# Four modulation tiles of each layer move beside the mixers, and key rows move into the expert search

**Profile.** How to read it: one execution, slowest core, us unless ns; L and a number is a source line. 1 busy time by engine, 2 the same in 40 slices (tenths; PEclk the granted TensorE clock), 3 DMA queues, 4 the chain that set the end, 5 groups by cost and what they waited for, 6 DMA issues and landing times. The chain is left out here.

```text
span 3604.6 us, 41907 instructions
## 1 busy us (share of the span) xinstructions
PE 2832.5 (79%) x15588; PEld 2202.7 (61%) x15588; DVE 2466.2 (68%) x3846; ACT 1025.4 (28%) x1461; POOL 969.9 (27%) x1028
## 2 busy tenths in 40 slices
PE   5888779947399657888779822555699999999999
PEld 4767358526287226687268420111598898997797
DVE  3656876687877787645976788788655655657654
ACT  2533220010200013533110010011344554545653
POOL 0000034464544461000054567777200000000000
PEclk8989779979699878988689955777899999999999
DMA  6664799999999995653999999999554455554253
GB/s 245 215 245 153 312 383 423 422 401 408 347 391 422 405 375 208 234 188 110 395 368 422 419 399 420 420 397 394 220 186 164 152 187 175 167 178 137 74 184 128
DMA packets 225445, 1033.96 MB, mean 287 GB/s; under 512 B 29256, under 2 KB 32408, under 8 KB 167192
## 3 DMA queue, kind: packets, MB, share of 16 engines
q0 software_dynamic: 147456, 536.94, 37.4%
q1 hardware_dynamic: 77848, 495.17, 37.2%
HBM read 1030.96 MB, written 1.05 MB: 286 GB/s over the span
## 5 line engine op out<-in xcount | busy, mean ns | idle before, releaser
L276 DVE TENSOR_TENSOR w_lo<-raw,w_hi 128x1024 fp32r<-128x1024 f32 (+1 forms) x460 | 551.3, 1205 | 526.3 <-ACT w_hi L263 525.6
L2015 POOL DMA_INDIRECT arena_layer<-in_peer_u,arena_layer x512 | 481.3, 940 | 1289.5 <-DVE arena_layer L1927 818.9
L2081 DVE CUSTOM_DVE_ANT_0 arena_layer<-arena_layer,ps 128x1024 f32<-128x1024 f32 x512 | 605.8, 1219 | 146.4 <-DMA arena_layer<-in_peer_u,arena_layer 140.5
L699 PE MATMUL ps<-hT_hi,w_hi 128*128 128x256 f32 x2240 | 641.7, 286 | 38.2 <-PEq L1200 16.4
L263 ACT ACTIVATE w_hi<-raw 128x1024 fp32r<-128x1024 f32 (+1 forms) x460 | 478.7, 1044 | 671.2 <-PE ps L699 669.7
L2077 DVE SCALAR_TENSOR_TENSOR ps<-arena_layer,ps 128x1024 f32<-128x1024 f32 x428 | 551.6, 1289 | 144.1 <-DMA arena_layer<-in_peer_v,arena_layer 118.8
L699 PE MATMUL ps<-hT_lo,w_hi 128*128 128x256 f32 x2240 | 640.2, 286 | 0.0
L699 PE MATMUL ps<-hT_hi,w_lo 128*128 128x256 f32 x2240 | 639.8, 286 | 0.0
L699 PE MATMUL ps<-parts_context,raw 128*128 128x256 f32 x2496 | 549.3, 384 | 51.1 <-PEq L923 51.1
L2015 POOL DMA_INDIRECT arena_layer<-in_peer_v,arena_layer x512 | 488.4, 954 | 288.6 <-DVE ps L2077 171.8
L699 PEld LDWEIGHTS ps<-parts_context,raw 128*128 128x128 f32 x2496 | 480.7, 193 | 119.7 <-issue 52.6
(11 more groups left out here) (389 smaller groups left out, 2803.6 us busy)
## 6 DMA issues: line engine op xcount, KB each, us to landing
raw<-in_ffn_w_gu SPq DMA_DIRECT2D x154, 1024.0 KB
raw<-in_w_mod SPq DMA_DIRECT2D x72, 1024.0 KB
raw<-in_ffn_w_down SPq DMA_DIRECT2D x70, 1024.0 KB
raw<-in_w_ada SPq DMA_DIRECT2D x48, 1024.0 KB
raw<-in_w_in SPq DMA_DIRECT2D x44, 1024.0 KB
raw<-in_conv_w_in SPq DMA_DIRECT2D x24, 1024.0 KB
raw<-in_w_o SPq DMA_DIRECT2D x8, 1024.0 KB
raw<-in_w_pq SPq DMA_DIRECT2D x8, 1024.0 KB
```

The source lines that it names most:

```text
L276: dve.tensor_tensor(self.lo[:, k, 0:n], self.raw_part(g, t, parity, k // 2, g.starts(t, k), g.starts(t, k + 1)), self.hi[:, k, 0:n].bitcas ...
L699: mm = pe.matmul(out_, stay, move, start=start and n == 0, stop=stop and n == len(combos) - 1, skip_group_check=True)
L2015: gp.indirect_dma_start(self.grow[:, slot % GR, :], None, self.tables[slot // half_way], bass.IndirectOffsetOnAxis(ap=self.index[:, k:k + ...
L2081: dve.tensor_tensor_reduce(row, row, self.tile, 1.0, 0.0, ALU.mult, ALU.add, cell).then_inc(row_used.sem, 1)
```

**Starting point.**

| | before |
|---|---|
| median of 3 runs | 3612.64 us (3602.43 to 3623.0) |
| profiled execution | 3606.51 us, span 3604.6 us |
| TensorE busy | 2832.5 us (79%) |
| VectorE busy | 2466.2 us (68%) |
| ScalarE busy | 1025.4 us (28%) |
| GpSimd busy | 969.9 us (27%) |
| read from memory | 1030.96 MB, 286 GB/s over the span |
| mean granted clock of TensorE | 0.878 |

**Reference program.**

```python
# first block, layer l
mod = silu(c) @ w_ada[l] + b_ada[l]
...
oa = hgrn2_chunkwise(...); ob = stick_breaking_attention(...)      # the mixers
...
# expert layer: 8 heads, the 16 best of 128 x 128 key pairs for each token
v1, i1 = lax.top_k(s1, 16); v2, i2 = lax.top_k(s2, 16)
top, pos = lax.top_k(v1[..., :, None] + v2[..., None, :], 16)
act = gelu(einsum('btd,bthkd->bthk', h, peer_u[idx]))              # key rows: dot products
y = einsum('bthk,bthkd->btd', gates * act, peer_v[idx])            # value rows
# second block, layer i
mx = (silu(c) @ w_mod[i] + b_mod[i]).reshape(9, 1024)
mz = (silu(c_ctx) @ w_mod[i] + b_mod[i]).reshape(9, 1024)
```

**Change tried.** Layer 0 has 16 tiles beside its mixers and layer 1 has 14; the four new ones of each are modulation tiles of the second block's layer of the same number. TensorE takes two tiles before the first level in place of one, and from there five halves in two levels in place of four. The weights of one and of two conditions (`c`, and `c` with `c_ctx`) lie in columns of their own. The search is given 1 head of key rows in layer 0 and 2 heads in layer 1, where it had none; the down projection of the first context stage of layer 0 gets 2 heads in place of 3, and the rows that run alone in layer 1 are 2 heads fewer, since their number is what is left.

```diff
-BESIDE_MIXERS = (12, 10)
-MOD_BESIDE = 2
+BESIDE_MIXERS = (16, 14)
+MOD_BESIDE = (4, 6)
...
-        n, source = modulation_tiles(
-            (w("w_ada", l), ADA_FIRST, 12),
-            (w("w_ada", 1), 0, ADA_FIRST) if l == 0 else (w("w_mod_2", 1), 0, MOD_BESIDE))
+        more = [(w("w_ada", 1), 0, ADA_FIRST)] if l == 0 else []
+        n, source = modulation_tiles((w("w_ada", l), ADA_FIRST, 12), *more,
+                                     (w("w_mod_2", l), 0, MOD_BESIDE[l]))
...
-        at = MOD_BESIDE * l
+        at = MOD_BESIDE[l]
         weights.add(f"mod{l}", 18 - at, EVEN, 512,
...
+        EXTRA = 4
...
-                beside.halves(pe, 0, 2)
+                beside.halves(pe, 0, EXTRA)
...
-                    beside.halves(pe, 2 + 2 * n, 4 + 2 * n)
+                    beside.halves(pe, EXTRA + 2 * n + n // 2, EXTRA + 2 * (n + 1) + (n + 1) // 2)
...
-                beside.halves(pe, 2 + 2 * NL, 4 + 2 * NL)
+                beside.halves(pe, EXTRA + 2 * NL + NL // 2, EXTRA + 2 * (NL + 1) + (NL + 1) // 2)
...
-                beside.halves(pe, 4 + 2 * NL, 2 * beside.tiles)
+                beside.halves(pe, EXTRA + 2 * (NL + 1) + (NL + 1) // 2, 2 * beside.tiles)
...
-                at = self.HOME - self.conditions * t
-                mm = strip_products(pe, 3, start, part, chunks, self.wide[:, :, at:at + STRIP], t == 0)
+                kind, column = self.each[t]
+                at = self.HOME - column
+                mm = strip_products(pe, 3, start, part, chunks,
+                                    self.wide[kind][0][:, :, at:at + STRIP], t == 0)
...
-        peer_select(l, sc, best, bestf, cand, pos, p12, eq, sel, index, gate, experts, 0)
+        peer_select(l, sc, best, bestf, cand, pos, p12, eq, sel, index, gate, experts, 1 + l)
         if l == 0:
-            context_ffn("z00", 0, 0, 0, experts, (1, 5, 3, 1))
+            context_ffn("z00", 0, 0, 0, experts, (1, 5, 2, 1))
```

More of the change, by code:

```diff
@@ L1698, in _build, with __init__ @@
     class SideModulation:
[L1707 to L1714, removed]
-            self.turned = ps[:, 3, 512:512 + 4 * STRIP].rearrange("p (b n) -> p b n", n=STRIP)
-            assert self.tiles * conditions <= STRIP
+        HOME = STRIP - 2
+        def __init__(self, targets):
+            self.targets = targets
+            self.row = side[:, 4 * STRIP * KC:4 * STRIP * KC + 512]
+            self.turned = ps[:, 3, 512:512 + 4 * STRIP].rearrange("p (b n) -> p b n", n=STRIP)
+            self.wide = {}
+            self.each = []
+            column = 0
+            for n, kind, dst, _ in targets:
+                if kind not in self.wide:
+                    first = 2 * STRIP * KC * len(self.wide)
+                    self.wide[kind] = (side[:, first:first + 2 * STRIP * KC]
+                                       .rearrange("p (c n) -> p c n", c=KC), dst.shape[2])
+                for _ in range(n):
+                    self.each.append((kind, column))
+                    column += dst.shape[2]
+            self.tiles = len(self.each)
+            assert column <= STRIP and len(self.wide) <= 2
         def spread(self, dve, v):
-            v.link(dve.memset(self.wide, 0.0))
-            v.tick(dve.tensor_copy(self.wide[:, :, self.HOME:self.HOME + self.conditions],
-                                   cond[:, :, 0:self.conditions]))
+            for kind, (wide, k) in self.wide.items():
+                v.link(dve.memset(wide, 0.0))
+                v.tick(dve.tensor_copy(wide[:, :, self.HOME:self.HOME + k], cond[:, :, kind:kind + k]))
         def halves(self, pe, first, last):
@@ L1754, in add_biases @@
                 for t in range(n):
-                    at = self.conditions * (first + t) + kind
+                    at = self.each[first + t][1]
                     cols = slice(4 * t, 4 * t + 4)
@@ L3577, in _build @@
     for l in range(DEPTH):
-        begin_stretch(f"layer{l}", 11264, 4096, 1024)
+        begin_stretch(f"layer{l}", 11264, 4096, 4 * STRIP * KC + 512)
         (qa, sg, km, ia, ga, qb, kb, vb, work) = carve(
@@ L3589, in _build @@
                vcol[:, 0, V_BADA + 48 * l + at:V_BADA + 48 * (l + 1)])
+        kept = 4 * MOD_BESIDE[l]
+        targets = [own, (MOD_BESIDE[l], 1, modcol[:, l, 0:kept], vcol[:, 1 + l, V_BMOD:V_BMOD + kept])]
         if l == 0:
[L3591 to L3595, removed]
+            targets.insert(1, (ADA_FIRST, 0, adacol[:, 1, 0:at].unsqueeze(2),
+                               vcol[:, 0, V_BADA + 48:V_BADA + 48 + at]))
+        beside = SideModulation(targets)
         assert beside.tiles == BESIDE_MIXERS[l]
```

**Effect.** Slower: a run takes 0.69% more time than it did.

The change made the kernel slower: 3638.15 us median against 3612.63 us, a ratio of 1.0069 with a 95% interval of 1.0057 to 1.0082, or 25 us. The profiled execution has a span of 3633.2 us, 28.6 us more than before.

A forecast was written before the change was run, and what follows sets the result against it. DMA engines were taken as full from the search to the end of the context work, VectorE as busy in the searches. Layer 0 -5.5 and layer 1 -2.5 us, mixers +11, gave +3: 3615 us, range 3594 to 3632.

The forecast's parts named there:

- The searches would grow by 14.5 and 38.6 us: Both searches: rows add 19.5 and 39 us on busy VectorE at 1.22 us each; tile waits of 5.0 and 0.4 go.
- Layer 0's down projection would give back 20 us: First context stage, layer 0: 16 rows fewer free 8.4 MB at 423 GB/s of full DMA engines, about 20 us.
- The lone rows of layer 1 would give back 41 us: Stretch of layer 1 with only key rows: 32 fewer free 16.8 MB at 412 GB/s, about 41 us.
- The mixers would pay 11 us in all: Both mixers: eight more halves of about 1 us on TensorE, 3 to 6 us a layer; layer 0's end another 3.
- The end was hidden, as forecast: End of layer 1's mixers: TensorE waits there 4.0 us for VectorE, which hides the tail of the added tiles.
- the way to the other side: Faster case: mixers take tiles free, search rows cost under 1.22 us; 3592 us; chance of over 0.5% faster 0.17.

**Why the prediction was wrong.**

The change puts four more 2 MB modulation tiles beside the mixers of each layer, and lets VectorE take 16 and 32 key rows in the two searches. The forecast was +3 us, no change that counts; the kernel became 25 us slower (ratio 1.0069, 1.0057 to 1.0082).

**The main cause** is in two parts of about equal size. With the tiles moved alone the kernel was 13 us slower (1.0035), with the key rows moved alone 17 us (1.0046). The tiles lengthened the mixers, in the changed kernel by 14.8 and 6.6 us, and alone gave back 4.6 us in the search of layer 0. The rows lengthened layer 0's search by 19.8 us and gave back 7.2 us, both against the tiles alone; in layer 1 they cost next to nothing. With the tiles, but with no key rows in layer 0's search, the kernel took 1.0026 of the time before, 16 us less than the changed one.

**The searches would grow by 14.5 and 38.6 us (1.22 us a row, less waits of 5.0 and 0.4 us for tiles):** right. They grew by 15.1 and 38.2 us. VectorE was busy for 94 of 99 us already, so each row came on top, and the wait of 5.0 us for tiles in layer 0 went away.

**Layer 0's down projection would give back 20 us, since its DMA engines were full (1.02, 423 GB/s):** this step failed. The row that carried the sum also said that TensorE was busy for 63.0 of 65 us, at a granted clock of 0.97. DMA engines and TensorE were full together, so emptying one shortened little. What came back lies in the last 43 us of the stage, where TensorE had 34.3 us of work: they became 37 us, with the DMA engines at 0.87, VectorE nearly idle, and TensorE busy for the same 34.3 us. All of layer 0 after the search gave back 7.8 us. It was not this stage alone: with the head taken out of the norm before the context convolution, that stretch lost 18 us of VectorE's work and became 7.4 us shorter, for behind it stands a chain of ScalarE and TensorE.

**The lone rows of layer 1 would give back 41 us, at the rate of the full DMA engines:** right in size. The stretch in which only key rows run went from 82.8 to 43.8 us, 39 us for 32 rows; the rest of layer 1 as a whole gave back 36 us, and 39 us with layer 1's rows alone in the search. But the rate of 412 GB/s came from a window ahead of the lone rows, and VectorE is as full in that stretch as the DMA engines (76.8 of 79.6 us, DMA share 1.01). A row is worth the same 1.22 us there that it costs in the search, so the move could not pay.

**The mixers would pay 11 us in all, 3 to 6 a layer and another 3 at the end of layer 0:** the mechanism was right, but this term was sized at about half of what came, 21.4 us (its own bounds add up to 9 to 15).

- The added products cost 5.2 us a layer, 10.3 us in both: 1.7 before the first level and 0.8 to 0.95 in each of four steps with a third half. With products of an eighth of the width these steps took their old times again.
- Half tiles that had not landed cost about 9 us in layer 0. Of these 6.2 lie in the last stretch, where eight halves were left in place of six and one lands about every 2.5 us: it took 20.5 us in place of 14.2. The other 3 lie in the first two levels. With half the bytes loaded the last stretch fell to 16.7 us and layer 0's mixers by 7 us, which bears this out.
- In layer 1 landings cost about 1.2 us, in the first level (7.9 us in place of 6.7 where the full clock held, in the kernel with the tiles alone). The end was hidden, as forecast: it took 9.61 us before and after.
- The clock explains next to none of the difference. What the levels took above their times at the full clock and without landings is about 3 us a layer in the execution before and in the one after.

The sizes of landings and clock are read from one execution of each kernel; only the half-bytes and narrow-products runs test the split.

**That the mixers have idle DMA and TensorE time which takes the tiles free** was the way to the other side. It did not come. TensorE was idle for 16 of 77 us; 3.8 of these were waits for half tiles, and most of the others waits of 0.4 to 2.3 us for VectorE. The longest, 2.3 us, lie in the third, fifth and seventh level, but the third halves went into the second, fourth and sixth and the step behind the seventh. No run put them where the long waits are.

**Not foreseen:** the parts help each other. Without the tiles' move, VectorE waited 8.6 us for rows in layer 0's search, with the DMA engines at 0.97, and 4.2 us in layer 1's; with it, no wait was left. The rows cost 8.8 us less search time that way, which the 15.1 and 38.2 us above already contain.

**What to carry to other kernels.**

A stage in which two engines are full gives nothing back when only one is relieved: before an item is taken out of a stage, look for a second engine that is nearly as full, and count only what stands beyond its work. Work that is hidden there is free, and becomes dear where it is moved onto the engine that sets the pace; and work moved from one stretch that an engine sets to another that the same engine sets is no gain. And idle shares inside a chain of hand-overs are not room for new work that is taken in order: what counts is whether the gap lies at the place of the insertion and whether the data have landed by then.

**What the runs showed of the hardware.**

Four instructions of fp32 products with 32 output columns each, to four strips, start within 0.02 us of each other and take 0.45 us together; two of them take the same. Leaving out every second product saved TensorE no time (1.91 us for eight instructions, 1.92 us for sixteen).

The products beside the mixers held up the clock. When they were narrowed to 64 columns, and TensorE's busy time in layer 1's mixers fell by 12 us, the granted clock went from 0.96 to 0.82 and the stretch became only 0.3 us shorter. The Trainium skill, "TensorE: Matmul & The Clock Gate", Part 1, says that the gate follows how busy the engine has been recently; by that the trace agrees, with 51 against 64 us busy in 79 us. An experiment that thins out TensorE's work therefore has to be read with its granted clock beside it.
